# Expert loop of a grouped mixture of experts: VectorE makes the output rows ahead of the low halves of the next second matrix

## What was changed

In `dve_step`, and in the same place of the last steps written out after the loop, the call that makes the output rows of tile t is moved ahead of the call that makes the low halves of `wo` for tile t + 1. Nothing else is changed.

```diff
@@ dve_step
                 split_lo(dve, "in", t + 2)
                 dve_hidden(dve, t + 1)
                 dve_rows(dve, t + 2)
+                dve_out(dve, t)
                 split_lo(dve, "out", t + 1)
-                dve_out(dve, t)
@@ after the loop
                 dve_hidden_lo(dve, MT - 2)
                 dve_hidden(dve, MT - 1)
+                dve_out(dve, MT - 2)
                 split_lo(dve, "out", MT - 1)
-                dve_out(dve, MT - 2)
                 dve_hidden_lo(dve, MT - 1)
                 dve_out(dve, MT - 1)
```

## What the kernel has to compute

```python
    w = w / jnp.sum(w, axis=-1, keepdims=True)
    flat_e = expert.reshape(-1)
    order = jnp.argsort(flat_e)
    tok = order // TOP_K
    sizes = jnp.bincount(flat_e, length=N_EXPERTS).astype(jnp.int32)
    xs = xt[tok]
    gate, up = jnp.split(lax.ragged_dot(xs, w_in, sizes), 2, axis=-1)
    y = lax.ragged_dot(jax.nn.silu(gate) * up, w_out, sizes)
    y = y * w.reshape(-1)[order][:, None].astype(y.dtype)
    return jnp.zeros_like(xt).at[tok].add(y).reshape(B, S, D)
```

## The kernel as it stood

| | before |
|---|---|
| median of 3 runs | 2022.4 us (2017.81 to 2024.92) |
| profiled execution, its own time | 2022.11 us |
| profiled execution, span | 2020.2 us |
| TensorE matmul busy | 1765.5 us (87%) |
| VectorE busy | 1355.0 us (67%) |
| ScalarE busy | 506.3 us (25%) |
| GpSimd busy | 421.8 us (21%) |
| granted TensorE clock, mean | 0.924 |

### Its profile

One profiled execution on the slowest core, in us unless ns is written; L12 is line 12 of the kernel. 1 busy time (PEld: TensorE's weight loads), 2 busy tenths in 40 slices (PEclk: granted clock), 3 DMA queues, 4 the chain that ended last, 5 costly groups with the idle time before them and its releaser, 6 DMA issues. The chain is left out here.

```text
span 2020.2 us, 22255 instructions
## 1 busy us (share of the span) xinstructions
PE 1765.5 (87%) x6333; PEld 1145.5 (57%) x6334; DVE 1355.0 (67%) x1877; ACT 506.3 (25%) x693; POOL 421.8 (21%) x435
## 2 busy tenths in 40 slices
PE   5897886999999998983782499999999999999997
PEld 2443332444544444432342378788888888888886
DVE  0099787999999999998116736737556774454332
ACT  1201012222232223012213034525334561332110
POOL 0002043021402140014005012212222232222111
PEclk9998998999989998995785599999999999999999
DMA  8434533112321132012016145847566866432110
GB/s 287 170 104 135 172 128 112 42 42 84 128 80 42 63 104 63 21 42 84 21 52 260 32 146 201 317 136 263 198 248 216 321 222 244 166 122 87 62 62 31
DMA packets 140634, 268.16 MB, mean 133 GB/s; under 512 B 10970, under 2 KB 76562, under 8 KB 140593
## 3 DMA queue, kind: packets, MB, share of 16 engines
q1 hardware_dynamic: 115680, 184.80, 26.8%
q0 software_dynamic: 24912, 82.86, 11.6%
HBM read 234.06 MB, written 41.42 MB: 136 GB/s over the span
## 5 line engine op out<-in xcount | busy, mean ns | idle before, releaser
L650 DVE SCALAR_TENSOR_TENSOR v<-u,wdw,v 128x512 f32<-128x512 f32 x960 | 655.1, 759 | 0.0
L385 PE MATMUL bank<-hT,w 128*128 128x512 f32 x1024 | 454.1, 605 | 26.0 <-DVE u L634 19.6
L385 PEld LDWEIGHTS bank<-hT,w 128*128 128x128 f32 x1024 | 198.6, 195 | 280.3 <-issue 273.5
L1044 PE MATMUL bank<-wi_h,xT_h 128*128 128x512 f32 x752 | 298.8, 397 | 7.0 <-issue 5.2
L1046 PE MATMUL bank<-wi_h,xT_l 128*128 128x512 f32 x752 | 294.9, 392 | 0.0
L1045 PE MATMUL bank<-wi_l,xT_h 128*128 128x512 f32 x752 | 294.5, 392 | 0.0
L408 PE MATMUL bank<-w,s 128*128 128x512 f32 x512 | 231.8, 607 | 28.1 <-ACT ybuf L551 17.4
L1203 DVE SCALAR_TENSOR_TENSOR hid<-gate,w_slot,bank 128x512 f32<-128x512 f32 x47 | 35.0, 746 | 262.4 <-ACT gate L1132 262.4
L408 PEld LDWEIGHTS bank<-w,s 128*128 128x128 f32 x512 | 96.9, 193 | 149.7 <-issue 112.5
L1044 PEld LDWEIGHTS bank<-wi_h,xT_h 128*128 128x128 f32 x752 | 142.2, 189 | 36.5 <-issue 8.3
L1046 PEld LDWEIGHTS bank<-wi_h,xT_l 128*128 128x128 f32 x752 | 142.0, 189 | 30.1
(11 more groups left out here) (195 smaller groups left out, 1947.1 us busy)
## 6 DMA issues: line engine op xcount, KB each, us to landing
wi<-in_moe_w_in_dram SPq DMA_DIRECT2D x128, 512.0 KB, 6.6
w<-in_conv_w_pw_dram SPq DMA_DIRECT2D x64, 512.0 KB, 5.3
wo<-in_moe_w_out_dram SPq DMA_DIRECT2D x64, 512.0 KB, 5.2
w<-in_w_ada_dram SPq DMA_DIRECT2D x7, 2048.0 KB, 13.7
s<-in_w_ada_dram SPq DMA_DIRECT2D x4, 2048.0 KB, 10.9
xt<-in_x_dram SPq DMA_DIRECT2D x16, 512.0 KB, 7.0
xr<-in_x_dram SPq DMA_DIRECT2D x16, 512.0 KB, 5.6
out_dram<-ybuf POOLq DMA_DIRECT2D x16, 512.0 KB, 4.2
```

What stands on the lines that cost most here:

```text
L385: last = pe.matmul(ps[cc][:], w1[:, cc, k, ag, :], hT[:, k, :], start=(k == 0), stop=(k == KD - 1))
L650: dve.scalar_tensor_tensor(out=v[:, ch, :], in0=u[:, ch, j:j + TB], scalar=wdw[:, ch, j:j + 1], in1=v[:, ch, :], op0=ALU.mult, op1=ALU.add ...
L1044: pe.matmul(ps, a_h, b_h, start=first, stop=False)
```

## A guess before measuring

TensorE was taken to set the time; five to seven pairs at a mean of 2.8 us give 14 to 20 us, less up to 4 us: +13 us, so 2035.0 us, range 2023.0 to 2047.0.

## Measured

Run time stayed within half a per cent, up by 0.36%.

| | before | after |
|---|---|---|
| median | 2022.0 us (15 runs) | 2029.6 us (15 runs) |
| lowest to highest | 2017.8 to 2025.1 us | 2026.5 to 2033.8 us |
| ratio, 95% interval | | 1.0036 (1.0028 to 1.0044) |
| profiled execution, its own time | 2022.1 us | 2032.2 us |
| profiled execution, span | 2020.2 us | 2030.5 us |

The change costs 7.6 us by the medians.

What follows compares the result with a forecast made beforehand.

Steps and rivals of the forecast that it cites:

- TensorE sets the time, so there is little to gain: Expert loop: ScalarE waited 318.8 us for the first product, TensorE's listed waits are small, so the change can take away little.
- The low halves of the second matrix now stand behind the end of the second product: VectorE, next tile beginning an expert: four wo_l instructions (5.23 us) follow the second product's end, output instructions and acc's landing.
- Only experts of two tiles pay: A wo_l set with a wi_l set at once behind it makes TensorE wait; elsewhere slack takes the shift.
- The pairs are five to seven, at 2.8 us: Of 15 wo_l sets, an estimated five to seven have a wi_l set right behind, at a mean of 2.8 us.
- the 4 us set against it: Deduction from the pairs' cost: up to 4 us of today's waits and of sets with less backlog.
- the 14 to 20 us: Cost of all wo_l sets with a wi_l set at once behind, before deductions: 14 to 20 us.
- TensorE waits from the moment that it wants hid, 17.7 us into the step: First case read: TensorE wants hid one 17.7 us step after 1591.8, at 1609.5, and waits 4.2 us.
- the sum: VectorE's work up to hid's end against TensorE's due time: 1613.7 against 1609.5 (4.2 us), 1648.4 against 1646.9 (1.5 us).
- acc lands late in the first of the two pairs that were read: First case: acc started on its landing at 1597.46; an earlier scatter may bring that to 1596; second product ends at 1591.8.
- the other side: Scatter leaves up to 5 us earlier, VectorE's 14.1 us of acc waits vanish: 2014 us; faster by over 0.3%: chance 0.10.

## Review

### Why the prediction was right, and where it was off

Forecast were 2035.0 us, 2023.0 to 2047.0, and a slower kernel; measured were 2029.6 us against 2022.0. The cost is 7.6 us where 13 were forecast.

- **TensorE sets the time, so there is little to gain.** Right. From 1180 us on its matmuls were busy for 823.5 of 840 us in the kernel before, and an undisturbed step took 17.7 us in both kernels.
- **The low halves of the second matrix now stand behind the end of the second product.** Right, and this is the main cause of the 7.6 us. VectorE's wait for that end grew from 95.7 to 139.4 us, and in the steps with a set of low halves for both matrices close together the work behind it no longer fits into a step. With those four sets alone put back in the old place the kernel took 2019.2 us; with those four alone in the new place 2035.9 us, against 2022.8 us of the kernel before. In the profiled execution of the latter some 4 us are a lower granted clock behind TensorE's longest waits; in the changed kernel itself the pairs ran at the upper one. With half of each set's work left out, the instruction that makes hid in such a pair started at 15.3 instead of 17.5 us of its step, and the kernel took 2023.5 us.
- **Only experts of two tiles pay.** Right in kind. The other eleven sets cost nothing in the new place.
- **The pairs are five to seven, at 2.8 us.** This is the step that failed. There are four. Each but the last made its step and the next 2.5 to 2.6 us longer than two undisturbed steps, and the last 5.0, so the mean was near (3.2); 4 times 2.8 us less the 4 us set against it is 7.2 us, and the 14 to 20 us came from the count. The 4 us of today's waits came out right too: the pairs of the kernel before lost 4.5 us. That these sizes fit is partly luck, as the next points show.
- **TensorE waits from the moment that it wants hid, 17.7 us into the step.** The mean came out near for the wrong reason. For hid itself TensorE waited only 0.4 us. Behind hid VectorE makes xT_l, and the next first product needs that, and then the expert's number. Over the traces of the kernels that load this number behind the wait, the time lost in a pair begins where hid starts about 15 us into the step: 0.2 us at 15.1, 0.4 at 15.3, 1.0 at 15.8, 2.0 at 16.9, 2.6 at 17.5. With the load moved ahead of the wait it was 0.0 us at 15.1 and 1.8 at 17.5. In two of the four pairs the kernel before had paid 2 us already, which the sum took for an on-time hid (1609.5 against 1609.5 us). These two lost only 0.4 and 0.6 us more by the change, where the sum gave one of them 4.2 us; the pair that was at 15.1 us before lost 2.3 us more, and the last one 4.8 us, where the sum gave it 1.5 us (its terms add up to 1.35).
- **acc lands late in the first of the two pairs that were read (4.2 us behind the end of the second product).** Off by 2.6 us: it was added at 1.6 us. The step before also had a set, its scatter left earlier, and the gather was back in time. So hid's instruction ended 18.2 us behind the second product's end and not the 21.9 us of the sum; the work from acc to hid took 16.6 and not 17.65 us, as wo_l came to 4.6 us and no branch showed ahead of wi_l. What was named for the other side (an earlier scatter brings acc in time) was real, but it takes away a wait that the new order has made less needful, and doesn't shorten the work.
- **A part that the sum didn't have.** The last pair has a step with one more wi_l set behind it. There VectorE waited 4.81 us for acc (below), hid started at 19.4 us, and the next step lost 2.0 us more. Of the 8.1 us that the pairs differ by in the two profiled executions, 4.8 come from here. Where the gather came in time, in the changed kernel with the early load of the expert's number, hid of that step started at 15.0 us. So this part may differ from run to run, which may be the 2.6 us by which the profiled execution lies above the median; no second trace of the changed kernel was taken to show it.

### What to carry to other kernels

An engine at two thirds of its time can still be full between two points: add up its work from the wait that it cannot start before (here the end of the second product) to the result that the limiting engine wants next, in the fullest step, and don't move filler work across that wait. Read the due time from the last of the things wanted (here xT_l and a register), not from the first, and look whether the kernel before is already over it. When only some data-dependent steps pay, count them in the trace before multiplying.

### What the runs showed of the hardware

**A register load is hidden only while the queue runs ahead.** The load of the expert's number cost TensorE nothing in an ordinary step, which took 17.69 us in the kernel before with it in either place. Behind a late operand it cost, with the register instructions around it, 1.73 - 0.94 = 0.8 us, and moved ahead of the wait it was gone. The Trainium skill, "DMA: Bandwidth & Descriptors", section "Latency and other measured facts", puts the floor of a tensor_load at about 600 ns. The trace differs: its records of TensorE's queue give the load itself (TENSOR_LOAD, from 1615.72 us on in the changed kernel's third pair) 0.30 us, and the rest of the 0.8 us is what stands between it and the next wait.

**A copy of one column on GpSimd waited through VectorE's whole wi_l set.** GpSimd's timeline of the changed kernel, at the last pair (L964 copies the row numbers for the next gather of acc), and VectorE's beside it:

```profile
1643.49 8.05 POOL L964 COPY aidx<-tok_i 128x1 int32 x1 [4.20 <-DMA out_dram<-acc,sidx]
...
1652.36 0.98 POOL L968 DMA_INDIRECT acc<-out_dram,aidx  x1 [0.70 <-issue]
```

```profile
1642.33 9.16 DVE L904 TENSOR_TENSOR wi_l<-wi,wi_h 128x1024 fp32r<-128x1024 f32 x8
1651.41 0.74 DVE L1203 SCALAR_TENSOR_TENSOR hid<-gate,w_slot,bank 128x512 f32<-128x512 f32 x1
...
1659.36 1.23 DVE L1213 TENSOR_TENSOR acc<-acc,ysb 128x1024 f32<-128x1024 f32 x1 [4.81 <-DMA acc<-out_dram,aidx]
```

The same copy takes 0.18 us where VectorE isn't at such a set. Here it ends at 1651.54 us, as the eight wi_l instructions end at 1651.49. The gather behind it goes out 8 us late, and VectorE pays 4.81 us for it a step later. In the kernel before, no such copy took over 1.2 us; after, three did (6.23, 5.62 and 8.05 us), and each ended with the set. What makes it wait for the rest of the set and not for one instruction stays open: that the set runs without a gap is not enough, as in the second pair of the changed kernel the eight took 9.17 us as well and the copy 1.11 us. The Trainium skill, "SBUF — State Buffer", section "SBUF: two separate sides", says that VectorE with two SBUF inputs and a GpSimd instruction that reads SBUF exclude each other from a shared pair of ports, for the whole of an instruction. The trace agrees as to the exclusion, and in most sets as to its length (0.9 to 1.2 us); the 8.05 us were not one instruction of 1.2 us but seven in a row.

**The granted clock fell behind some of TensorE's longer waits, and that is counted with the waits.** Three stretches (busy time and count by engine, then the granted clock, the DMA share and GB/s): the loop's first step in the kernel before, the same step with the early load in the changed kernel, and the step behind the third pair with only the pairs in the new place.

```profile
1181.00:1186.00 5.00, 4.89 (x15) 3.89 (x16) 1.23 (x1) 1.32 (x2) 0.99 (x2) 0.66 0.59 193
1181.00:1186.00 5.00, 4.92 (x22) 4.09 (x23) 2.49 (x3) 2.62 (x3) 1.96 (x2) 1.00 0.70 208
1621.00:1626.00 5.00, 5.00 (x13) 3.95 (x14) 1.91 (x2) 0.00 (x0) 1.01 (x1) 0.55 1.03 409
```

In the first, TensorE had waited 0.59 and then 1.82 us; for 3.4 us its clock was the lower of its two levels, 1.2 and not 2.4 GHz, and the step lost 1.6 us. In the second it had waited 0.59 and 0.95 us, and in the third 2.37 and 1.34 us. The waits alone don't decide it: with the pairs in the old place it waited 0.59 and 1.82 us in the loop's first step too, and the clock stayed at 2.4 GHz. In the pairs of the kernel before and of the changed kernel (waits of up to 0.4 and 1.8 us) the clock stayed at 2.4 GHz, and in the loop's first step it fell in both, so the profiled executions show no part of it in the 7.6 us.
